# Sample attention of a decoder step: scores on four 64x32 tiles, values on four 128x32 column tiles

**Trace summary.** One profiled execution on the slowest core, in us unless ns is written; L12 is line 12 of the kernel. 1 busy time (PEld: TensorE's weight loads), 2 busy tenths in 40 slices (PEclk: granted clock), 3 DMA queues, 4 the chain that ended last, 5 costly groups with the idle time before them and its releaser, 6 DMA issues. The chain is left out here.

```text
span 2388.9 us, 37062 instructions
## 1 busy us (share of the span) xinstructions
PE 2157.0 (90%) x11587; PEld 1571.2 (66%) x11587; DVE 793.4 (33%) x2159; ACT 453.1 (19%) x1037; POOL 353.9 (15%) x423
## 2 busy tenths in 40 slices
PE   7999999888999879998869989699999999999980
PEld 5676675658999835766535535277777777777760
DVE  3434431570000056664226668311111111111115
ACT  1111110330000036663201100011111111111111
POOL 0000000113222012111000000012222222222211
PEclk9999997886999869998979999899999999999995
DMA  6111000527888440002232200389999999999974
GB/s 252 50 35 50 30 26 10 180 71 243 288 285 288 105 118 10 10 6 98 124 118 97 72 10 36 126 312 352 350 353 353 358 360 353 350 353 358 351 241 168
DMA packets 183737, 439.09 MB, mean 184 GB/s; under 512 B 49836, under 2 KB 119413, under 8 KB 157209
## 3 DMA queue, kind: packets, MB, share of 16 engines
q1 hardware_dynamic: 129968, 327.48, 36.9%
q0 software_dynamic: 26016, 85.16, 13.8%
q10 hardware_dynamic: 27648, 25.18, 3.3%
HBM read 383.02 MB, written 69.78 MB: 190 GB/s over the span
## 5 line engine op out<-in xcount | busy, mean ns | idle before, releaser
L2537 PE MATMUL e_pG<-e_gate,e_xT 128*128 128x256 f32 x1072 | 244.8, 382 | 1.1 <-ACT e_xT L2577 1.1
L2537 PE MATMUL e_pG<-e_up,e_xT 128*128 128x256 f32 x1072 | 242.3, 379 | 0.0
L2551 PE MATMUL e_pY<-e_down,e_hT 128*128 128x512 f32 x536 | 241.2, 593 | 0.5 <-ACT e_hT L2594 0.5
L966 PE MATMUL ph<-pages,weight_room 128*128 128x128 f32 x2048 | 232.2, 276 | 0.0
L966 PEld LDWEIGHTS ph<-pages,weight_room 128*128 128x128 f32 x2048 | 230.6, 193 | 0.7 <-issue 0.2
L2537 PEld LDWEIGHTS e_pG<-e_up,e_xT 128*128 128x128 f32 x1072 | 203.7, 190 | 27.7
L2537 PEld LDWEIGHTS e_pG<-e_gate,e_xT 128*128 128x128 f32 x1072 | 200.5, 192 | 26.5 <-ACT e_xT L2577 1.6
L2491 POOL DMA_INDIRECT s_acc<-e_y,add_rows x67 | 106.4, 1588 | 572.7 <-ACT e_y L2611 567.4
L2623 DVE TENSOR_TENSOR e_h<-e_silu,e_pG 128x256 f32<-128x256 f32 x67 | 28.2, 421 | 436.2 <-ACT e_silu L2590 436.2
L2551 PEld LDWEIGHTS e_pY<-e_down,e_hT 128*128 128x128 f32 x536 | 96.9, 191 | 96.9 <-issue 96.8
L302 PEld LDWEIGHTS pX<-weight_room,w_in_sb 128*128 128x128 f32 x1152 | 138.1, 202 | 2.0 <-DMA w_in_sb<-i_w_in 0.8
(11 more groups left out here) (513 smaller groups left out, 2872.1 us busy)
## 6 DMA issues: line engine op xcount, KB each, us to landing
e_gate<-i_exp_gate SPq DMA_DIRECT2D x67, 1024.0 KB, 6.8
e_up<-i_exp_up SPq DMA_DIRECT2D x67, 1024.0 KB, 8.8
e_down<-i_exp_down SPq DMA_DIRECT2D x67, 1024.0 KB, 8.1
pages<-i_cache_kv_cmp ACTq DMA_DIRECT2D x192, 128.0 KB, 6.2
pages<-i_cache_kv_cmp SPq DMA_DIRECT2D x192, 128.0 KB, 5.8
pages<-i_cache_kv_cmp POOLq DMA_DIRECT2D x128, 128.0 KB, 5.8
w_in_sb<-i_w_in SPq DMA_DIRECT2D x3, 2048.0 KB, 19.1
weight_room<-i_x SPq DMA_DIRECT2D x8, 512.0 KB
```

Of the source, the lines that this page charges most:

```text
L966: mm = nc.tensor.matmul(ph[h][:, kv * P:kv * P + n], w1[:, kv, c], moving(c, kv), start=(c == 0), stop=(c == EC - 1))
L2537: mm = nc.tensor.matmul(pG[u][:, at:at + FE], xT[u][:, c], w[u][:, c], start=(c == 0), stop=(c == DC - 1))
L2551: mm = nc.tensor.matmul(pY[u][:, h], hT[u][:, f], wd[u][:, f, h * 512:(h + 1) * 512], start=(f == 0), stop=(f == 1))
```

**Timings so far.**

| what | before |
|---|---|
| time, median | 2387.2 us |
| profiled execution: time, span | 2390.57 us, 2388.9 us |
| TensorE, VectorE, ScalarE busy, share of the span | 90%, 33%, 19% |
| sample attention, first score product to last result | about 1120 to 1222 us of the span |
| 1180 to 1192 us (a steady piece): TensorE, VectorE, ScalarE busy | 10.47, 3.72, 3.27 us |
| granted TensorE clock, 1180 to 1192 and 1192 to 1204 us | 1.00, 0.86 |
| TensorE busy, 1192 to 1204 us | 9.06 us |

**Computes.**

```python
def attend_gathered(q, k, v, mask):
    s = jnp.einsum('...hgd,...hkd->...hgk', q, k, preferred_element_type=jnp.float32) * HEAD_DIM ** -0.5
    p = masked_softmax(s, mask[..., None, :])
    return jnp.einsum('...hgk,...hkd->...hgd', p.astype(v.dtype), v)
```

**Change tried.** Scores: each quarter is a product of its own, with 64 rows of keys and its own 32 query columns, on a tile of 64 x 32 of the array; the zeros are no longer multiplied. Values: each quarter is a product of its own, with 32 stationary columns and 64 moving ones, on a tile of 128 x 32; only the diagonal blocks are computed. The output of a piece is then 128 x 64 in place of 128 x 256, and the weighting of the six outputs is one VectorE operation in place of eight.

```diff
-        Oall = k.qrT[:, 1:3, 0:3 * 256].rearrange("p c (u n) -> p c u n", n=256)
+        Oall = k.qrT[:, 1, 0:NU * HD].rearrange("p (u e) -> p u e", e=HD)
...
                 for yy in range(2):
-                    for x in range(2):
-                        mm = nc.tensor.matmul(pS[:, yy], q2[:, gr, x].rearrange("p x h c -> p (x h c)"),
-                                              KT[s % 2][:, x, yy * 512:(yy + 1) * 512], start=(x == 0), stop=(x == 1))
+                    for part in range(4):
+                        x, h = part // 2, part % 2
+                        rows = slice(h * 64, h * 64 + 64)
+                        mm = nc.tensor.matmul(pS[part * 32:part * 32 + 32, yy], q2[rows, gr, x, x, h],
+                                              KT[s % 2][rows, x, yy * 512:(yy + 1) * 512], start=True, stop=True)
...
                 for i in range(8):
-                    mm = nc.tensor.matmul(pD[:, 0:256], PT[:, i], values_of(s, i), start=(i == 0), stop=(i == 7))
+                    for part in range(4):
+                        cols = slice(part * 32, part * 32 + 32)
+                        mm = nc.tensor.matmul(pD[cols, 0:HD], PT[:, i, cols], values_of(s, i)[:, part // 2, part % 2],
+                                              start=(i == 0), stop=(i == 7))
                     if i == 0 and s < 2:
-                        nc.tensor.matmul(pD[:, 0:HD], own_PT[:], k.window[:, 1, s, QR], start=False, stop=False)
+                        nc.tensor.matmul(pD[0:32, 0:HD], own_PT[:, 0:32], k.window[:, 1, s, QR], start=False, stop=False)
...
-                nc.scalar.copy(Oall[:, s // 3, s % 3], pD[:, 0:256]).then_inc(o_copied, 1)
+                nc.scalar.copy(Oall[:, s], pD[:, 0:HD]).then_inc(o_copied, 1)
...
-            for xh in range(4):
-                part = slice(xh * 32, xh * 32 + 32)
-                for c in range(2):
-                    nc.vector.tensor_tensor(OW[part, 3 * c:3 * c + 3], Oall[part, c, :, xh * HD:(xh + 1) * HD],
-                                            bcast(diff[part, 3 * c:3 * c + 3].rearrange("p (u a) -> p u a", a=1), [32, 3, HD]), ALU.mult)
+            nc.vector.tensor_tensor(OW, Oall, bcast(diff[:].rearrange("p (u a) -> p u a", a=1), [P, NU, HD]), ALU.mult)
```

**Estimate beforehand.** Sample attention was taken as a serial chain with TensorE its longest engine. Savings on scores, values, weighting and copies summed to about 20 us; less 3 us for waits and clock, the forecast was 2370 us, range 2361 to 2379.

**Effect.** New time over old: 0.9895, so faster.

| what | before | after |
|---|---|---|
| time, median | 2386.63 us (2385.31 to 2387.29, 4 runs) | 2360.9 us (2359.23 to 2364.64, 4 runs) |
| ratio, 95% interval | | 0.9895 (0.9878 to 0.9912) |
| profiled execution: time, span | 2390.57 us, 2388.9 us | 2359.23 us, 2357.6 us |
| sample attention, first score product to the store of its result | 1120.19 to 1221.84: 101.65 us | 1115.78 to 1192.58: 76.80 us |

The kernel is 25.7 us faster, 1.1%. Sample attention alone is 24.85 us shorter in the two traces. The profiled spans differ by 31.3 us; 4.4 us of that lie ahead of the stage and 2.0 us behind it, in code that the change does not touch: in the profiled executions of this study the first score product starts anywhere from 1112.7 to 1120.6 us.

What follows compares the result with a forecast made beforehand.

Steps and rivals of the forecast that it cites:

- scores, four tiles at a time: Sample attention's score products: sixteen records run four at a time, 1.7 us, saving 1.6 us a piece, 9.5 us in six.
- values: Sample attention's value products: 64 records at 30 to 35 ns, about 2.1 us, saving 1.4 us a piece, 8 us in all.
- eight weighting operations into one: End of sample attention: eight VectorE operations of 2.51 us become one of 384 elements, saving 1.9 us.
- shorter ScalarE copies: Sample attention's output copies on ScalarE become smaller and give back some 0.5 us.
- taken off for waits and the lower clock: 3 us off the sum: exponential and key copies don't shrink, and a less busy TensorE may get the lower clock.
- The deduction: The 3 us taken off the summed savings in sample attention, for unshrunk exponential and key copies and a possible lower clock.
- the strongest way to a slower kernel: Sample attention's four tiles, two sharing each 64 rows, do not run together: about 2409 us; chance of slower 0.06.

**Why the direction was right and the size too small.**

The forecast was 2370 us, within 2361 to 2379; measured were 2360.9 us, a tenth of a microsecond under the lower end. The gain was 25.7 us where 17 had been forecast.

**The main cause of the outcome** is that four tiles of the array work at the same time, on a path that TensorE sets. With the changed kernel's own value products put into another order, all those of one tile in a row, the 64 records of a piece took 3.18 us in place of 1.10, a steady piece 9.81 us in place of 7.73, and the kernel 2371.7 us in place of 2360.9. The values still stream as many columns as before (64 records of 64 for 16 of 256), so being cut smaller would have saved little by itself. For the scores it is the trace of the changed kernel that shows it: sixteen records, 0.43 us each, in 1.92 us; they start in four groups of four, the groups 0.43 to 0.45 us apart and the four of a group within 21 ns.

The Trainium skill, in "TensorE: Matmul & The Clock Gate", Part 3 on packing small matmuls, says the same of tiles at different positions: they run concurrently, a pack lasting little longer than one product. The trace agrees, with four float32 products in the time of one on both tile shapes. The section also says that matmuls start and end in program order. This case does not bear that out: with the scores' loops turned, so that each tile had four records in a row, they still took 1.94 us, and the first four records to start stood within 40 ns of each other, too close for one tile: records of other tiles, later in the program, started ahead of the first tile's second.

Term by term, from the starts of TensorE's instructions in the two traces (six pieces each):

| term | forecast | measured |
|---|---|---|
| scores, four tiles at a time | 9.5 us | 9.9 us: 1.6 to 1.7 us in each of five pieces, 1.8 us in the first |
| values | 8 us | 16.7 us: 2.4 to 2.6 us in four pieces, 3.2 and 3.5 us in the two that ran at the lower clock |
| eight weighting operations into one | 1.9 us | 1.96 us (2.51 to 0.55 us) |
| shorter ScalarE copies | 0.5 us | 0.1 us on the path, after the last piece; the others hide behind the turning of keys |
| taken off for waits and the lower clock | 3 us | 3.8 us (the sum of the terms, 28.6, less the 24.85 by which the stage became shorter) |

**The step that failed** is the size of one term, the values: 8 us were forecast and 16.7 us measured. The forecast took 30 to 35 ns for each of the 64 small records, because another stretch showed 32 records with four columns in 2.03 us, 63 ns each, and I read that as the rate at which TensorE issues. It was not: all 32 records there wrote to one tile of 64 columns and each waited for the one before. Alternating between two tiles they took 1.10 us. The changed values start one record in about 14 ns (64 records in 1.10 us, the last of which lasts 0.22 us), each with a weight load of its own, and so come close to the 0.85 us a piece that streaming alone allows. Here too the 14 ns are the tiles' pace and not TensorE's: on each tile a record starts every 56 ns, and the four of a group start 7 ns apart. The 8.7 us by which this term was too small are as much as the whole miss (25.7 less 17 us); every other term came within 0.8 us of its forecast.

**The two parts apart.** The change of the scores alone brought 6.6 us (2380.0 us), the values and the weighting alone 16.8 us (2369.84 us), together 23.4 of 25.7. The scores alone fell short of their 9.5 us little in the steady pieces, which gained 1.4 us each, but in the first stretch, which gained nothing, and in the two window pieces, which took 21.18 us at a granted clock of 0.68 where the kernel before took 19.28 at 0.82.

**The deduction was right in size.** The clock is most of it. The first stretch, from the first scores to the first values, kept its length (13.10 and 13.26 us), with the clock at 0.87 before and 0.75 after: 1.4 us went to the last transposes ahead of the values, 4.11 us at half the clock where they took 2.71 at the full one, and 0.57 us to a wait for VectorE's choice of blocks, which the longer scores had covered. Where the first gathered keys are turned, 4.29 us pass to the next scores in place of 3.35, at a clock of 0.76 in place of 1.00. The change to the tiles is a smaller part: from the last transposed exponentials to the scores TensorE takes 0.09 us more in a steady piece. The lower clock in the first stretch need not come from the shorter scores: the kernel with the scores of before and the new values has the same instructions there as the kernel before, and it took 14.50 us at 0.76. Each kernel has one trace, and what sets the clock in these stretches stays open; no run varied it by itself.

**What did not happen.** The four tiles running one after another, the strongest way to a slower kernel, would have made the scores 6.8 us a piece, since two tiles share each half of the rows. They took 1.92 us: sharing rows is no obstacle when the column tiles differ.

**What to carry to other kernels.**

Where a product fills only a part of the array, because its stationary operand has few columns or is padded with zeros, cut it into tiles at different rows or columns, and let the tiles alternate in the program: here four tiles side by side turned 3.4 us of values into 1.0, and sixteen records in a row on one tile gave most of it back. Before a rate is read from small products in a trace, look which tile each of them writes to; a row of products on one tile shows that tile's own pace and not the engine's. And count the gain only where the engine is on the path: the six copies became shorter by 0.16 us each, and only the last was worth anything.

**What was not expected of the hardware.**

Products of different tiles overtake each other. Four records in a row on each tile cost nothing for the scores (1.94 us after 1.92) and almost nothing for the values (1.17 us after 1.10), while sixteen in a row cost 2.08 us a piece. A short line for each tile explains both, and the starts of the single records show its length: with sixteen in a row, the next tile's first record starts when three of the sixteen are still to start, in each of the four gathered pieces. Three records waiting on a tile hold up no other tile, then, and more seem to; only two, four and sixteen in a row were run.

TensorE took a weight load and a product in every 14 ns, more than four times the rate that the 63 ns of the trace before seemed to allow, and the four records of a group started 7 ns apart.
